# Norm weights as ready columns in one transfer, broadcast transfers for positions and lambdas, and a new order of the first splits

**Profile.** How to read it: one execution, slowest core, us unless ns; L and a number is a source line. 1 busy time by engine, 2 the same in 40 slices (tenths; PEclk the granted TensorE clock), 3 DMA queues, 4 the chain that set the end, 5 groups by cost and what they waited for, 6 DMA issues and landing times.

```text
span 1278.5 us, 15834 instructions
## 1 busy us (share of the span) xinstructions
PE 1255.8 (98%) x6457; PEld 610.7 (48%) x6457; DVE 423.1 (33%) x779; ACT 289.5 (23%) x474; POOL 19.5 (2%) x27
## 2 busy tenths in 40 slices
PE   8999999999899999999999999999999999999997
PEld 7988998988533333333333333333333333333332
DVE  5556657654322222222222222222222222222223
ACT  4787464554310100000010010000001001000002
POOL 1010002000000000000000000000000000000000
PEclk9999999999999999999999999999999999999999
DMA  8533335585699999999999999999999999999984
GB/s 288 203 133 132 133 133 197 205 322 186 252 428 386 424 427 429 425 428 429 429 428 428 430 429 428 428 430 429 429 428 429 428 430 428 427 430 426 429 357 165
DMA packets 56069, 454.43 MB, mean 355 GB/s; under 512 B 5494, under 2 KB 9756, under 8 KB 31452
## 3 DMA queue, kind: packets, MB, share of 16 engines
q1 hardware_dynamic: 56028, 453.84, 86.0%
HBM read 452.78 MB, written 1.05 MB: 355 GB/s over the span
## 4 chain that ended last, share of the span: by engine, by line
PE 93%; DVE 3%; ACT 1%; issue 1%; DMA 1%; SPq 0%
PE bank L909 35%; PE bank L936 18%; PE bank L481 6%; PE bank L483 6%; PE bank L482 6%; PE bank L870 5%; PE bank L899 5%; PE bank L853 4%; PE bank L926 2%; PE bank L863 2%; PE bank L882 2%; DVE ring_split L1318 1%; DMA scr<-in_lambda_k 1%; PE bank L888 1%; PE bank L766 0%
## 5 line engine op out<-in xcount | busy, mean ns | idle before, releaser
L909 PE MATMUL bank<-ring,scr 128*64 128x512 f32 x2048 | 451.5, 594 | 0.0
L909 PEld LDWEIGHTS bank<-ring,scr 128*64 128x64 f32 x2048 | 144.4, 137 | 298.0 <-issue 298.0
L936 PE MATMUL bank<-ring,scr 128*64 128x512 f32 x1008 | 228.2, 595 | 0.0
L1690 DVE TENSOR_TENSOR xs<-bank,xs 128x512 f32<-128x512 f32 x128 | 82.4, 686 | 387.6 <-PE bank L870 387.6
L1221 ACT ACTIVATE scr<-scr 128x512 f32<-128x512 f32 x32 | 20.2, 630 | 568.4 <-DVE scr L1713 568.4
L936 PEld LDWEIGHTS bank<-ring,scr 128*64 128x64 f32 x1008 | 69.7, 137 | 130.4 <-issue 126.8
L1318 DVE TENSOR_TENSOR ring_split<-ring,ring_split 128x1024 fp32r<-128x1024 f32 x88 | 106.4, 1221 | 47.6 <-ACT ring_split L990 46.7
L990 ACT ACTIVATE ring_split<-ring 128x1024 fp32r<-128x1024 f32 x88 | 92.5, 1058 | 73.5 <-PE bank L483 65.6
L481 PE MATMUL bank<-hT_split,ring_split 128*128 128x256 f32 x320 | 91.0, 284 | 0.0
L483 PE MATMUL bank<-hT_split,ring_split 128*128 128x256 f32 x320 | 89.9, 281 | 0.0
L482 PE MATMUL bank<-xn_split,ring_split 128*128 128x256 f32 x320 | 89.8, 281 | 0.0
(11 more groups left out here) (251 smaller groups left out, 1060.6 us busy)
## 6 DMA issues: line engine op xcount, KB each, us to landing
ring<-in_w_gate_up SPq DMA_DIRECT2D x128, 2048.0 KB, 14.9
ring<-in_w_down SPq DMA_DIRECT2D x63, 2048.0 KB, 16.0
ring<-in_w_in SPq DMA_DIRECT2D x9, 2048.0 KB, 8.0
ring<-in_w_mem_kv SPq DMA_DIRECT2D x4, 2048.0 KB, 8.1
ring<-in_w_out SPq DMA_DIRECT2D x2, 2048.0 KB, 8.3
ring<-in_w_mem_q SPq DMA_DIRECT2D x2, 2048.0 KB, 8.4
ring<-in_w_mem_o SPq DMA_DIRECT2D x2, 2048.0 KB, 8.4
ring<-in_w_in SPq DMA_DIRECT2D x4, 512.0 KB, 7.2
```

What stands on the lines that cost most here:

```text
L909: ins = pe.matmul(bank[k // 2][SLOTS * (k % 2):SLOTS * (k % 2) + SLOTS, :], xe[:, (j + 1) % 2, 2 * (q % 2) + r, q // 2, :], w[:, r, HALF * ...
L936: ins = pe.matmul(bank[2][SLOTS * h:SLOTS * h + SLOTS, :], actT[:, P * r + SLOTS * q:P * r + SLOTS * q + SLOTS], w[:, r, HALF * h:HALF * h ...
L1690: ins = dve.tensor_tensor(part, bank[b + h][:, :], part, ALU.add)
```

**Old kernel.**

| what | value |
|---|---|
| time, median of three runs (lowest to highest) | 1280.91 us (1279.52 to 1282.88) |
| span of the profiled execution | 1278.5 us |
| TensorE busy, share of the span | 1255.8 us, 98% |
| VectorE, ScalarE busy | 423.1 us, 289.5 us |
| chain that ended last, share by engine | PE 93%, DVE 3%, ACT 1%, issue 1%, DMA 1% |
| longest waits of TensorE after 19 us | 1.8 us, 1.4 us (two waits), 0.9 us |
| first tile of x ready for ScalarE; square root done | 4.52 us; 7.4 us |
| high parts of the first four transposed tiles, ScalarE | 10.53 us, 1.57 us together |
| high part of one weight quarter, ScalarE | 1.06 us |
| issue of the first weight quarter, and time to its landing | 2.19 us, 6.1 us |
| issue of the first lambda, of the third weight quarter | 6.29 us, 8.11 us |
| successive matmuls of unit 0, start to start | 0.12 us, 96 in a unit |
| start of the transposes of mem, behind unit 1 | 42.65 us |
| the angles on VectorE (L1379 to L1396) | 22.73 to 27.7 us |

**Task.**

```python
h = rms_norm(x, norm_mix)                       # x / sqrt(mean(x^2) + eps) * norm_mix
sb_q, sb_k, sb_v, d_q, d_k, d_v, g_sb, g_diff = split(h @ w_in)
o_sb = stick_breaking_attention(sb_q, sb_k, sb_v)            # 8 heads of 64, no positions
q1, q2, k1, k2 = rope(d_q and d_k in halves, positions)      # cos and sin of positions * inv
lam = exp(sum(lambda_q1 * lambda_k1)) - exp(sum(lambda_q2 * lambda_k2)) + lambda_init
o_diff = rms_norm(differential_attention(q1, q2, k1, k2, d_v, lam), diff_subln) * (1 - lambda_init)
x = x + (sigmoid(g_sb) * (o_sb @ w_up_sb) + sigmoid(g_diff) * (o_diff @ w_up_diff)) @ w_out
x = x + cross_attention(rms_norm(x, norm_mem_q), rms_norm(mem, norm_mem_kv))
x = x + moe(rms_norm(x, norm_ffn))              # top 4 of 32 experts, clamped SwiGLU
out = rms_norm(x, norm_final)
```

**Change tried.** A host function lays out the identity, the four norm weights and the sub-norm weight as columns, with a permuted copy of one of them, in one array; one transfer brings it where the identity came. The transposes of norm weights and the two copies out of PSUM fall away. Positions and the four lambdas (now one array) are broadcast over the partitions by two transfers behind the weight quarters and the constants; the matmul that spread the positions and the cast are gone. The normalised x goes to a buffer of its own (the place of kTm), each half with its own semaphore. ScalarE and VectorE split the first weight quarter ahead of the transposed tiles, and the second `keep_busy` has 2 matmuls in place of 5. The part of the diff that is left out renumbers constants, declares semaphores and drops arguments.

```diff
 
+def head(norm_mix, norm_mem_q, norm_mem_kv, norm_ffn, diff_subln):
+
+    rows = [np.eye(P, dtype=np.float32)]
+    rows += [g.reshape(KC, P).T for g in (norm_mix, norm_mem_q, norm_mem_kv, norm_ffn)]
+    rows += [diff_subln.reshape(1, P).T,
+             norm_ffn.reshape(2, 2, P, 2).transpose(2, 1, 3, 0).reshape(P, KC)]
+    return np.ascontiguousarray(np.concatenate(rows, axis=1))
+
...
         ring, ring_split = sb_split("ring", [P, RING, UNIT], RING)
+        head_gains = sb("head_gains", [P, P + GAINS])
         cst = sb("cst", [P, C_COLS])
...
         hT_high = hT_split
         hT_low = xn_split.rearrange("p a (k t) -> p (a k) t", t=T)
+        xn_first = kTm.rearrange("p k t -> p (k t)").rearrange("p (a d) -> p a d", a=TT)
...
         lamr = scr[:, 4736:4992].rearrange("p (r d) -> p r d", r=4)
-        gffn = scr[0:4, 4992:5248]
-        posi = scr[0:1, 5248:5504].bitcast(I32)
-        grows = scr[0:33, 5504:5632]
+        posi = scr[:, 5248:5504].bitcast(I32)
...
-        ident = cst[:, C_ID:C_ID + P]
+        ident = head_gains[:, 0:P]
+        gT = head_gains[:, P:P + 33]
+        gperm = head_gains[:, P + 33:P + GAINS]
         ones = cst[:, C_ONE:C_ONE + P]
         one = cst[:, C_ONE:C_ONE + 1]
-        posf = scr[0:1, 3840:4096]
...
             for a in range(TT):
                 sp.dma_start(xs[:, a, :], x[0, P * a:P * a + P, :]).then_inc(x_in[a], 16)
-            sp.dma_start(cst[:, 0:2 * P], consts[:, 0:2 * P]).then_inc(ident_in, 16)
-            first_quarter(0)
-            for r, g in enumerate((norm_mix, norm_mem_q, norm_mem_kv, norm_ffn)):
-                sp.dma_start(grows[8 * r:8 * r + 8, :],
-                             g.rearrange("a (k p) -> (a k) p", p=P)).then_inc(gains_in, 16)
-            sp.dma_start(grows[32:33, :], diff_subln).then_inc(gains_in, 16)
-            sp.dma_start(gffn[:, :], norm_ffn.rearrange("a (u n) -> (a u) n", u=4)).then_inc(gains_in, 16)
-            first_quarter(1)
-            sp.dma_start(posi[:, :], positions).then_inc(small_in, 16)
-            for r, g in enumerate((lambda_q1, lambda_k1, lambda_q2, lambda_k2)):
-                sp.dma_start(lamr[:, r, :], g.partition_broadcast(P)
-                             .rearrange("p a d -> p (a d)")).then_inc(small_in, 16)
-            first_quarter(2)
-            first_quarter(3)
-            sp.dma_start(cst[:, 2 * P:], consts[:, 2 * P:]).then_inc(const_in, 16)
+            sp.dma_start(head_gains[:, :], gains).then_inc(ident_in, 16)
+            for q in range(4):
+                first_quarter(q)
+            sp.dma_start(cst[:, :], consts).then_inc(const_in, 16)
+            sp.dma_start(posi, positions.partition_broadcast(P)
+                         .rearrange("p a d -> p (a d)")).then_inc(positions_in, 16)
+            sp.dma_start(lamr, lambdas.partition_broadcast(P)).then_inc(lambdas_in, 16)
 
             def by_columns(w, c0):
...
                 if n or g:
                     pe.wait_ge(rot_read, 2 * n + g)
-                else:
-                    pe.wait_ge(gain_ready, 1)
                 pe.wait_ge((bank0_read, bank1_read)[g], use((U_DQ, U_DK)[n]) + 1)
...
             keep_busy(9, hT.rearrange("p k t -> p (k t)"), 0)
 
             pe.wait_ge(ident_in, 16)
-            pe.wait_ge(gains_in, 16 * 6)
-            pe.transpose(bank[6][:, 0:33], grows[:, :], cst[0:33, C_ID:C_ID + 33])
-            for j in range(2):
-                i = pe.transpose(bank[6][:, 40 + 4 * j:44 + 4 * j], gffn[:, j:T:2],
-                                 cst[0:4, C_ID:C_ID + 4])
-            i.then_inc(gain_rows_T, 1)
             for half in range(2):
-                turn(0, xn, half, lambda a: pe.wait_ge(xn_ready, 1))
-            pe.wait_ge(pos_ready, 1)
-            pe.matmul(bank[7][:, 0:T], cst[0:1, C_ONE:C_ONE + P], posf, start=True,
-                      stop=True).then_inc(pos_spread, 1)
-            keep_busy(5, xs[:, 0, :], 0)
+                turn(0, xn_first, half, lambda a: pe.wait_ge((xn0_ready, xn_ready)[a], 1))
+            keep_busy(2, xs[:, 0, :], 0)
             for n in range(U_UPS):
                 if n == 0:
...
             i.then_inc(sq_ready, 1)
             act_e.wait_ge(ms_ready, 1)
             act_e.activation(st[:, 2:4], st[:, 0:2], ACT.Sqrt).then_inc(rt_ready, 1)
+            high_of_unit(0, (0,))
             act_e.wait_ge(ident_in, 16)
-            act_e.wait_ge(gain_ready, 1)
-            turned_to(hT_high, 0, 0, (0, 1))
-            high_of_unit(0, (0,))
-            turned_to(hT_high, 0, 0, (2, 3))
+            turned_to(hT_high, 0, 0)
             high_of_unit(0, (1, 2, 3))
             def fold(ap):
...
             def turned_to(high, low, k, g0, pairs=range(4)):
 
-                if k < 2:
+                if k == 1:
                     dve.wait_ge(turned, 4 * k + 4)
                 for p in pairs:
                     dve.wait_ge(turned_high, 4 * k + p + 1)
...
 
-            norm(0, xs, xn)
-            dve.wait_ge(gain_rows_T, 1)
-            dve.tensor_copy(gT[:, :], bank[6][:, 0:33])
-            dve.tensor_copy(gperm[:, :].rearrange("p (u j h) -> p j h u", j=2, h=2),
-                            bank[6][:, 40:48].rearrange("p (j h u) -> p j h u", j=2, h=2)
-                            ).then_inc(gain_ready, 1)
-            dve.wait_ge(small_in, 16 * 5)
-            dve.tensor_copy(posf, posi[:, :]).then_inc(pos_ready, 1)
-            dve.wait_ge(gain_ready, 1)
-            dve.tensor_scalar(st[:, 88:89], gT[:, 32:33], 1.0 - LAMBDA_INIT, None, ALU.mult)
+            mean_square(0)
+            for a in range(TT):
+                dve.tensor_scalar(xn_first[:, a, :], xs[:, a, :], st[:, 2 + a:3 + a], None,
+                                  ALU.mult).then_inc((xn0_ready, xn_ready)[a], 1)
 
...
 
-            turned_to(hT_high, hT_low, 0, 0, (0, 1))
             low_of_unit(0, (0,))
-            turned_to(hT_high, hT_low, 0, 0, (2, 3))
+            dve.wait_ge(ident_in, 16)
+            turned_to(hT_high, hT_low, 0, 0)
             low_of_unit(0, (1, 2, 3))
-
+            dve.tensor_scalar(st[:, 88:89], gT[:, 32:33], 1.0 - LAMBDA_INIT, None, ALU.mult)
 
 
             dve.wait_ge(const_in, 16)
-            dve.wait_ge(pos_spread, 1)
-            link(dve.tensor_scalar(ang[:, T:2 * T], bank[7][:, 0:T], cst[:, C_INV:C_INV + 1], None,
+            dve.wait_ge(positions_in, 16)
+            link(dve.tensor_scalar(ang[:, T:2 * T], posi, cst[:, C_INV:C_INV + 1], None,
                                    ALU.mult))
 
             link(dve.tensor_scalar(angn[:, T:2 * T], ang[:, T:2 * T], 1.0 / (2 * math.pi), ROUNDER,
@@ -1419,6 +1397,7 @@
                 if n == 0:
                     norm(1, ms, ms)
 
...
                 if n == 0:
                     norm(1, ms, ms)
 
+                    dve.wait_ge(lambdas_in, 16)
                     for r in range(2):
                         i = dve.tensor_tensor_reduce(scr[:, 4608 + HEAD * r:4608 + HEAD * r + HEAD],
                                                      lamr[:, 2 * r, :], lamr[:, 2 * r + 1, :], 1.0, 0.0,
...
     arrays = {"in_consts": constants()}
+    arrays["in_gains"] = head(*(np.asarray(inputs[name]) for name in
+                                ("norm_mix", "norm_mem_q", "norm_mem_kv", "norm_ffn", "diff_subln")))
+    arrays["in_lambdas"] = np.concatenate(
+        [np.asarray(inputs[f"lambda_{name}"]) for name in ("q1", "k1", "q2", "k2")], axis=0)
     arrays.update((f"in_{name}", np.ascontiguousarray(inputs[name])) for name in _INS)
```

More of the change, by code:

```diff
@@ L57 @@
 MOE_SLOT = [5, 6, 7, 1, 4, 2, 0, 3]
-C_ID, C_ONE, C_NTRI, C_NONE, C_ROT, C_STRI, C_SLOT, C_DMASK = (P * i for i in range(8))
-C_IOTA = 8 * P
+GAINS = 41
+C_ONE, C_NTRI, C_NONE, C_ROT, C_STRI, C_SLOT, C_DMASK = (P * i for i in range(7))
+C_IOTA = 7 * P
 C_EIDX = C_IOTA + E
@@ L78, in constants @@
     p = np.arange(P)
-    c[:, C_ID:C_ID + P] = np.eye(P)
     c[:, C_NTRI:C_NTRI + P] = -(p[:, None] >= p[None, :]).astype(np.float32)
@@ L110, in use, with layer @@
     return n + g + min(max(n - U_UPS, 0), 2)
-def layer(nc, consts, x, mem, positions, norm_mix, w_in, lambda_q1, lambda_k1, lambda_q2,
-          lambda_k2, diff_subln, w_up_sb, w_up_diff, w_out, norm_mem_q, norm_mem_kv, w_mem_q,
-          w_mem_kv, w_mem_o, norm_ffn, w_router, b_router, w_gate_up, b_gate_up, w_down, b_down,
+def layer(nc, consts, gains, lambdas, x, mem, positions, w_in, w_up_sb, w_up_diff, w_out, w_mem_q,
+          w_mem_kv, w_mem_o, w_router, b_router, w_gate_up, b_gate_up, w_down, b_down,
           norm_final, out):
@@ L150, in layer @@
         mask_split = ctx.enter_context(nc.sbuf_tensor("mask_split", [P, 2, P], F32R))
-        gT = sb("gT", [P, 33])
-        gperm = sb("gperm", [P, KC])
         st = sb("st", [P, 96])
@@ L248, in layer @@
         brow = vm[:, 1, 856:888]
-        ident = cst[:, C_ID:C_ID + P]
+        ident = head_gains[:, 0:P]
+        gT = head_gains[:, P:P + 33]
+        gperm = head_gains[:, P + 33:P + GAINS]
         ones = cst[:, C_ONE:C_ONE + P]
```

(9 more changed lines are left out.)

**Estimate beforehand.** TensorE was taken to bound the kernel, busy for 98% of the span; an earlier end of unit 0 gains 7.1 us and two terms return 1.3 us: 1280.9 - 7.1 + 1.3 = 1275.1 us, range 1271.8 to 1279.5 us.

**Outcome.** Run time stayed within half a per cent, down by 0.37%.

The kernel after takes 1276.39 us, the median of eight runs (1274.60 to 1278.44), against 1281.56 us of the kernel before in the same comparison (1279.52 to 1282.88). The medians lie 5.2 us apart. The ratio, estimated from all runs of both, is 0.9963 with a 95% interval of 0.9952 to 0.9973, so 0.37% faster.

The account below looks back on a forecast made before the run.

Parts of the forecast that it names:

- the first low part of the weights until 10.7 us: Start of unit 0: first weight quarter lands about 8.5 us, ScalarE until about 9.5 us, low part 1.2 us more.
- those of the activations until 14.0 us: Before unit 0: eight low parts of the transposed tiles cost 8 x 0.41 = 3.3 us, to 14.0 us.
- the second quarter's at 15.2 us: In unit 0: low part of the second weight quarter comes at 15.2 us, when TensorE has about done the first.
- the end of unit 0 at 23.8 us, 7.1 us earlier: Unit 0: three remaining quarters take 72 x 0.12 = 8.6 us, ending at 23.8 us against 30.9 us before.
- the one on the kernel before: Start of unit 0 before: at 19.43 us because VectorE stood 4.88 us for the lambdas, then formed the low parts.
- That TensorE bounds what follows and so all of the 7.1 us stay: After unit 0: TensorE, busy for 98% of the span, bounds the rest, so the 7.1 us gained stays.
- The two terms that the sum gave back: Early units: about 1 us for a clock fall with fewer fillers, 0.3 us for broadcasts ahead of unit 1.
- The forecast way to the slower side: Ahead of unit 1: broadcasts of 256 KB at 27 GB/s, unit 1 at 29 us or later, 1285 us; slower 0.04.

**Why the prediction was right, and where it was not.**

The time was right. Forecast was 1275.1 us, with 1271.8 to 1279.5 us as the range and 0.73 for faster by over 0.3%; measured were 1276.39 us and a ratio of 0.9963.

**The main cause.** TensorE bounds this kernel, and its first two units now begin earlier. Two things had to come together, and both come from the transfers of the lambdas. First, VectorE no longer waits for the lambdas ahead of its first low parts: its 4.88 us of idleness became 0.42 us, the low parts of the activations begin at 10.70 us in place of 15.06 us, and that of the first weight quarter at 9.06 us in place of 16.63 us. Second, unit 1 lands at 20.98 us in place of 25.10 us, because the queue no longer falls to 27 GB/s while the lambdas are broadcast: between 8 and 16 us it moved 2.69 MB in place of 1.41 MB. Together they moved the transposes of mem, behind unit 1, from 42.65 to 35.54 us.

Each alone falls short. With the wait alone moved in the kernel before, the transposes came at 39.71 us (ratio 0.9978), since TensorE then stood 2.08 us for unit 1. With four early lambda transfers in the kernel after and no wait for them, unit 0 kept its lead, but unit 1 landed at 24.27 us, and in the traced execution, the slowest of ten, TensorE stood 2.85 us, ran at half the clock until past 32 us and came to the transposes at 41.38 us (ratio 0.9976). Both edits made in the kernel before, the wait moved and the four lambda transfers issued behind the constants, with everything else as it was, gave 1276.86 us and a ratio of 0.9963 (0.9949 to 0.9977), the ratio of the whole change. So these two carry the gain, as far as the times can tell. What the columns, the new order and the shorter fillers add is too small for the times to show; in the traces it is 3.1 us at the transposes (38.67 and 35.54 us), 2.4 us at 163 us. Of the 3.1 us, 1.07 us are standing for unit 1 and 2 us a later end of unit 0 (26 us against 23.7 us). The fillers held unit 0 by at most 0.1 us there: it began at 14.43 us, and the low part of its first weight quarter was ready at 14.38 us, behind four transposed tiles on ScalarE. This points to the new order of the splits, in which that low part is ready at 10.28 us; order and columns weren't tried apart.

**Step by step.**

- Forecast were the first low part of the weights until 10.7 us, those of the activations until 14.0 us and the second quarter's at 15.2 us; the trace has 10.3 us, 13.9 us, and the second quarter's matmuls from 15.11 us. Right to 0.4 us and better.
- Forecast was the end of unit 0 at 23.8 us, 7.1 us earlier. It is 15.11 + 8.6 = 23.7 us, and the transposes of mem come 7.1 us earlier. Right.
- The step that failed is the one on the kernel before, that unit 0 began at 19.43 us because VectorE stood for the lambdas and only then formed the low parts. The first low parts were ready at 17.85 us. Unit 0 began when the five filler calls ended, which ran at half the clock from 15.75 us, behind the matmul that waited for the positions' cast, which itself stood behind the wait for the lambdas. So the wait did set the start, but by another path, 1.6 us longer than that of the low parts. With one filler call left of five, unit 0 began at 17.85 us. It gained 0.18 us at the transposes of the traced execution, since the clock then stayed at half until about 21.3 us; the medians of the two kernels lie 1.8 us apart, which this trace doesn't explain. The sum held because it was worked out from the ends of the work after the change, and not by taking the wait away from the time before.
- That TensorE bounds what follows and so all of the 7.1 us stay was too simple. Of 7.1 us, 5.6 us were left between the profiled executions and 5.2 us between the medians. Between the profiled ones 0.7 us went until 163 us, in small steps, and between 90 and 166 us TensorE had no longer waits than before. There each matmul of the weight units starts 119.9 ns after the one ahead of it, where it was 118.5 ns (means of some 300 between 104 and 160 us). All four traces with the change, the whole or most of it, have 119.9 to 120.0 ns there and lose 0.7 us of their lead between the transposes and 163 us; all four without it have 118.5 to 118.7 ns, and they lose 0.13 us at most. What in the changed kernel makes them slower was not found. Another 0.6 us went between 332 and 344 us: 0.25 us as TensorE waited 1.06 us for VectorE in place of 0.81 us, and 0.34 us at half the clock. A stretch of 3.4 us at half the clock stands there in both kernels, and it met more of the work after than before: the eight matmuls of the first gather took 3.29 us before and 3.63 us after.
- The two terms that the sum gave back (1.0 us for a fall of the clock in the first quarter, as fewer fillers run, and 0.3 us for the landing of unit 1) did not occur in the profiled execution: the clock was 1.00 throughout 2 to 26 us, and TensorE had no wait for unit 1. Their sum of 1.3 us stood in, by luck, for the 1.5 us (spans) or 1.9 us (medians) lost later.
- The forecast way to the slower side, in which two broadcasts of 128 KB each pass at 27 GB/s (that takes 9.7 us, where 9 us was said) and hold up unit 1, did not come. As single transfers of 1 KB a partition behind the constants they went with the stream: 374 GB/s between 12 and 14 us and 380 GB/s between 14 and 16 us. What had slowed the queue was the lambdas in four transfers of 256 B a partition from four arrays: when those four were moved behind the constants, the slow stretch moved with them (44 GB/s between 15 and 16 us, 384 GB/s two microseconds on). Four transfers of the same size from the rows of one array cost less (148 to 230 GB/s between 9 and 11 us), so the small pieces don't explain it by themselves.

The first gather of the MoE part at the two rates, by the groups of TensorE between 320 and 350 us: line, tiles, count, busy us, mean ns of one, idle before. The kernel after:

```profile
L839 PE MATMUL bank<-xn,scr 128*64 128x512 f32 x8 | 3.6, 1052 | 0.9 <-DVE scr L1596 0.9
...
L885 PE MATMUL bank<-vm,scr 128*64 128x512 f32 x8 | 1.9, 605 | 0.0
```

Eight matmuls of the same shape take 3.6 us at half the clock and 1.9 us at the full one; before, the first group took 3.3 us.

The runs of the kernel after scatter too: four have a mean clock of 0.996 or more and spans of 1272.9 to 1273.9 us, four have 0.995 or less and spans of 1275.4 to 1276.6 us. Only one of the eight has a trace, so where the clock fell in the others can't be said. But the traces of all eight kernels show one place that can do it. From the ten `keep_busy` matmuls of the routing stage to the first expert's products, the same work takes 11.1 to 13.4 us, according to where the clock falls to half. It takes 11.13 us in the three traces in which the fall comes on the `keep_busy` matmuls (4.09 us for them in place of 2.40 us), 11.88 us in the kernel before, 12.47 us in the kernel after, and 13.35 us in the trace with the wait moved and the lambdas behind the constants. So the 0.6 us lost there need not belong to the change, and a single trace can mislead by 2 us.

**What to carry to other kernels.**

When a wait is taken away at the start of a kernel bound by one engine, forecast the end of the first stage from what each engine must still do, and then look at the arrival of the next stage's data: the lead lasts only if that comes earlier as well. Small transfers ahead of the weights are not all alike. Six of norm weights, with 0.25 to 0.58 us of issue each, took nothing measurable from the stream (1.94 MB had moved by 8 us with them and without them); four broadcasts of 32 KB from four arrays slowed it for 5 us. So look at the rate of the queue around each of them before counting them, issue what is needed late behind what is needed early, and await it where it is read. And compare whole kernels by many runs: one trace tells where time went, but its clock may fall in another place next time.

**What the runs showed of the hardware.**

- Four broadcasts of 256 B to each of 128 partitions, each from an array of its own, slowed the queue: to 27 GB/s between 10 and 12 us in the kernel before, to 44 GB/s between 15 and 16 us where they stood behind the constants. At the 380 GB/s of other stretches their 128 KB would pass in 0.35 us (an estimate). With the same sizes read from rows of one array, between the quarters in the kernel after, the queue fell only to 164 GB/s between 9 and 10 us, and to 175 GB/s once more between 15 and 16 us; the second fall is unexplained. One broadcast of 1 KB a partition at that place left 263 GB/s between 9 and 10 us, with a second fall to 271 GB/s between 15 and 16 us. Behind the constants, the same broadcast and one of the positions left the queue at 374 to 380 GB/s. The Trainium skill says in "DMA: Bandwidth & Descriptors", section "Why small descriptors are slow (HBM only)", that for a piece of 256 B a fixed cost per packet is 3 of 11 cycles, 27%. The direction agrees; the measured loss is many times that, and the measurement decides. Whether the size of the pieces, the repeated source, their number or the separate arrays does it was not separated.
- Nearly the same kernel ran its matmuls at two paces at the same granted clock of 1.00: 118.5 to 118.7 ns from start to start in the four traces without the change, 119.9 to 120.0 ns in the four with it. The cause is open.
- After TensorE stood 2.08 us the clock stayed at 1.00; after 2.85 us, following a full unit of work, it went to 0.50. These are single executions. In the kernel before it stood 3.6 us with a row of fillers behind, and the clock averaged 0.55 between 16 and 18 us. The stretches hold two levels only, half (1.2 GHz) and full (2.4 GHz), and mixtures where a change falls inside one. The Trainium skill says the same in "TensorE: Matmul & The Clock Gate", section "Part 1: The HAM clock gate (the "warmup" mystery)", and that the place of the change varies from run to run; the scatter of the mean clock between 0.994 and 0.997 over eight runs of one kernel fits that.
